# Third buffer for the modulation weights, w_in in three pieces, three of four pooled groups on VectorE

**Profile.** How to read it: one execution, slowest core, us unless ns; L and a number is a source line. 1 busy time by engine, 2 the same in 40 slices (tenths; PEclk the granted TensorE clock), 3 DMA queues, 4 the chain that set the end, 5 groups by cost and what they waited for, 6 DMA issues and landing times.

```text
span 913.0 us, 12916 instructions; the slowest of 8 cores (906.5 to 913.0 us)
## 1 busy us (share of the span) xinstructions
PE 746.7 (82%) x3716; PEld 346.9 (38%) x3716; DVE 556.5 (61%) x821; ACT 449.9 (49%) x846; POOL 297.7 (33%) x350
## 2 busy tenths in 40 slices
PE   0249576857896954857999999999999999999996
PEld 0024222313332324323454545445454544444443
DVE  0023684537789687558888888888888862223222
ACT  1134762726784754447666666666666642111111
POOL 1011294181366294413343434343433330000000
PEclk9967787969876865779999999999999999999998
DMA  9999808823772534476962121212121235443431
GB/s 182 179 196 201 157 8 147 131 75 96 185 168 90 127 92 100 117 154 149 164 109 47 24 47 24 47 24 47 24 47 24 47 60 182 115 116 94 131 100 70
DMA packets 58230, 93.53 MB, mean 102 GB/s; under 512 B 29584, under 2 KB 38172, under 8 KB 57392
## 3 DMA queue, kind: packets, MB, share of 16 engines
q0 software_dynamic: 10544, 35.52, 24.1%
q1 hardware_dynamic: 47064, 55.56, 22.6%
q10 hardware_dynamic: 552, 1.62, 0.6%
HBM read 101.87 MB, written 19.53 MB: 133 GB/s over the span
## 4 chain that ended last, share of the span: by engine, by line
PE 70%; DVE 6%; DMA 6%; issue 6%; ACT 5%; POOL 3%; another core or an unknown queue 1%; SPq 0%; DVEq 0%; ACTq 0%; POOLq 0%
PE ps L538 35%; PE ps L561 17%; PE ps L456 5%; DMA sb_stage<-w_ada 4%; PE ps L501 3%; PE ps L437 3%; PE ps L400 2%; DMA x1scr<-sb_xh 2%; POOL sb_pAB L1314 1%; PE ps L398 1%; PE ps L552 1%; PE ps L470 1%; DVE sb_rt L1114 1%; ACT sb_junk L654 1%
## 5 line engine op out<-in xcount | busy, mean ns | idle before, releaser
L538 PE MATMUL ps<-sb_h2raw,sb_wu 128*128 128x512 bf16 (+1 forms) x1760 | 335.3, 352 | 6.3 <-DVE sb_acc L1163 3.2
L538 PEld LDWEIGHTS ps<-sb_h2raw,sb_wu 128*128 128x128 bf16 x1760 | 165.8, 97 | 175.2 <-issue 9.4
L1385 POOL TENSOR_TENSOR sb_fT<-sb_acc 128x510 bf16<-128x510 f32 (+1 forms) x110 | 122.5, 1113 | 222.6 <-ACT sb_acc L803 173.7
L799 ACT ACTIVATE sb_acc<-ps,sb_beff,sb_vecs 128x510 f32<-128x510 f32 x176 | 133.9, 777 | 76.1 <-PE ps L538 75.4
L1159 DVE SCALAR_TENSOR_TENSOR sb_acc<-ps,sb_vecs,sb_acc 128x510 f32<-128x510 f32 (+1 forms) x220 | 143.1, 668 | 46.4 <-ACT sb_acc L799 46.4
L1163 DVE SCALAR_TENSOR_TENSOR sb_acc<-ps,sb_vecs,sb_acc 128x510 f32<-128x510 f32 (+1 forms) x220 | 136.5, 663 | 0.1
L561 PE MATMUL ps<-sb_wdA,sb_fT 128*128 128x512 bf16 x576 | 126.9, 379 | 0.0
L456 PE MATMUL ps<-sb_hT,sb_w_in_sb 128*128 128x512 bf16 (+1 forms) x320 | 78.6, 416 | 21.0 <-DVE sb_rt L1114 15.7
L1175 DVE SCALAR_TENSOR_TENSOR sb_rt<-ps,sb_stats,sb_G 128x1024 f32<-128x1024 f32 x16 | 20.5, 1284 | 110.6 <-ACT sb_stats L635 110.6
L561 PEld LDWEIGHTS ps<-sb_wdA,sb_fT 128*128 128x128 bf16 x576 | 56.4, 98 | 68.0
L501 PE MATMUL ps<-sb_w_out_sb,sb_mixT 128*128 128x512 bf16 x272 | 71.4, 431 | 11.0 <-ACT sb_mixT L756 9.5
(11 more groups left out here) (155 smaller groups left out, 811.8 us busy)
## 6 DMA issues: line engine op xcount, KB each, us to landing
sb_stage<-w_ada POOLq DMA_DIRECT2D x6, 2048.0 KB, 44.3
sb_wu<-w_up POOLq DMA_DIRECT2D x22, 512.0 KB, 6.3
sb_x1l<-x1scr SPq DMA_DIRECT2D x17, 512.0 KB, 5.2
yp<-sb_x1l SPq DMA_DIRECT2D x16, 512.0 KB, 3.9
sb_xn<-xp SPq DMA_DIRECT2D x11, 512.0 KB, 12.4
sb_wdA<-w_down POOLq DMA_DIRECT2D x1, 4608.0 KB, 33.3
sb_xr<-xp SPq DMA_DIRECT2D x8, 512.0 KB, 7.0
x1scr<-sb_xr SPq DMA_DIRECT2D x8, 512.0 KB, 4.7
```

Of the source, the lines that this page charges most:

```text
L538: ins = pe.matmul(ps[:, 2 * (n % 4) + h, 0:N], lhsT=wu[:, j % 4, kk, h, :], rhs=h2T[:, kk, c0:c0 + N], start=(kk == 0), stop=(kk == 7))
L799: act.activation(out=u_acc(n, h), in_=u_ps(n, h, 0), func=AF.Identity, scale=v_ffn(h, j, 2), bias=bias).then_inc(a_acc, 1)
L1385: g.tensor_tensor(out=fT[:, j, c0:c0 + N], in0=acc[:, n % 3, 0, 0:N], in1=acc[:, n % 3, 1, 0:N], op=ALU.mult).then_inc(g_f, 1)
```

**Starting point.**

| | before |
|---|---|
| time, median of 3 runs | 913.04 us (912.25 to 913.35) |
| the profiled execution | 914.52 us, its slowest core's span 913.0 us |
| spans of the eight cores | 906.5 to 913.0 us |
| PE, DVE, ACT, POOL busy | 82%, 61%, 49%, 33% |
| PE busy in the first 400 us (sum of ten stretches of 40 us) | 247.3 us |
| chain of waits that ended last | PE 70%, DVE 6%, DMA 6%, issue 6%, ACT 5%, POOL 3% |

**Reference program.**

```python
def _layer(x, c, conv_buf, h0, pool_buf, ffn_buf, pos0, ...):
    mod = einsum('bd,de->be', silu(c), w_ada) + b_ada          # w_ada: 1024 x 6144
    sh1, sc1, ga1, sh2, sc2, ga2 = split(mod[:, None, :], 6)
    h = _rms(x, g_pre1) * (1 + sc1) + sh1
    u = einsum('btd,de->bte', h, w_in)                         # 1024 x 1536
    xb, gb, pb = u[..., :512], u[..., 512:1024], u[..., 1024:]
    xc, new_conv = _causal_dwconv(xb, conv_buf, w_conv, b_conv)
    hr, h_last = _rglru(xc, h0, w_a, b_a, w_i, b_i, lam)       # gates, then a scan over time
    lru_out = hr * gelu(gb)
    pz, new_pool = _multiscale_pool(pb, pool_buf, pos0)        # windows 2, 4, 8, 16 for four groups of 128
    pz = (four 128x128 products with w_pool) * pool_scale
    m = einsum('bte,ed->btd', concatenate([lru_out, pz]), w_out)
    x = x + ga1 * _rms(m, g_post1)
    h2 = _rms(x, g_pre2) * (1 + sc2) + sh2
    x = x + ga2 * _rms(conv_ffn(h2), g_post2)                  # w_up, 3 taps, gelu * gate, w_down
```

**Change tried.** The modulation parts use three buffers (0, 1, 2, 0, 1, 0); the third lies where w_out will lie, so w_out is requested after part 2 is used. w_in comes in three pieces of four 128-column groups in the order x0 g0 x1 g1, x2 g2 x3 g3, pooled; `shift_in` and `ev_bin` follow in three pieces. `ada(2)` moves ahead of `Q(1, 0)`, `ada(4)` and `ada(5)` ahead of `W(0, 0)`, with other banks. The pooled sum of group 2 moves from GpSimd to VectorE in all five tiles; group 3 stays on GpSimd. The x rows of tile 1 are requested after the first `Q`, those after them once the first `P` is done.

```diff
@@ -162,6 +162,7 @@
         stage = at("stage", 7936, [128, 2, 8, 1024], BF16)
+        stage2 = at("stage2", 68160, [128, 8, 1024], BF16)
         bada = at("bada", 40960, [12, 512])
@@ -190,8 +191,8 @@
         d_gb = [sem("d_gb%d" % i) for i in range(4)]
-        d_ada = [sem("d_ada%d" % i) for i in range(2)]
-        d_win = [sem("d_win%d" % i) for i in range(2)]
+        d_ada = [sem("d_ada%d" % i) for i in range(3)]
+        d_win = [sem("d_win%d" % i) for i in range(3)]
         d_wg, d_wpool, d_wout = sem("d_wg"), sem("d_wpool"), sem("d_wout")
@@ -276,7 +277,7 @@
-            return (v_pz, 2 * k + g + 1) if g < 2 else (g_pz, 2 * k + g - 1)
+            return (v_pz, 3 * k + g + 1) if g < 3 else (g_pz, k + 1)
@@ -322,7 +323,20 @@
         def ada_bank(pi):
-            return {1: 4, 3: 6, 4: 4, 5: 4}.get(pi, 0)
+            return {1: 4, 2: 6, 4: 4}.get(pi, 0)
+
+
+        ADA_SLOT = (0, 1, 2, 0, 1, 0)
+
+        def ada_slot(pi):
+            return (stage2[:] if ADA_SLOT[pi] == 2 else stage[:, ADA_SLOT[pi]]), d_ada[ADA_SLOT[pi]], 16 * ADA_SLOT[:pi + 1].count(ADA_SLOT[pi])
+
+        def win_at(c):
+
+            return 2 * (c % 4) + c // 4 if c < 8 else c
+
+        def bin_bank(b):
+            return b % 2
@@ -376,19 +390,20 @@
                 need(a_silu, 1)
-                need(d_ada[pi % 2], 16 * (pi // 2 + 1))
+                wada, done, cnt = ada_slot(pi)
+                need(done, cnt)
                 if pi == 2:
+                    need(a_th, 4)
+                elif pi == 3:
                     need(a_T, 8)
-                elif pi == 3:
-                    need(a_th, 4)
                 elif pi == 4:
                 elif pi == 5:
-                    need(v_ada, 5)
+                    need(a_Z, 4)
                 if pi in (1, 4):
                         for k in range(8):
-                            ins = pe.matmul(ps[:, lo, c * 17:(c + 1) * 17], lhsT=stage[:, pi % 2, k, c * 128:(c + 1) * 128], rhs=silu[:, k, :],
+                            ins = pe.matmul(ps[:, lo, c * 17:(c + 1) * 17], lhsT=wada[:, k, c * 128:(c + 1) * 128], rhs=silu[:, k, :],
                                             start=(k == 0), stop=(k == 7))
@@ -397,7 +412,7 @@
                     for k in range(8):
-                        ins = pe.matmul(ps[0:17, lo + half, :], lhsT=silu[:, k, :], rhs=stage[:, pi % 2, k, half * 512:(half + 1) * 512],
+                        ins = pe.matmul(ps[0:17, lo + half, :], lhsT=silu[:, k, :], rhs=wada[:, k, half * 512:(half + 1) * 512],
                                         start=False, stop=(k == 7))
@@ -405,15 +420,18 @@
                 need(d_win[b], 16)
-                for c in ((0, 1, 2, 3, 4, 5, 6, 7), (8, 9, 10, 11))[b]:
+                need(a_T, 4)
+                if b == 2:
+                    need(v_bin, 1)
+                for c in range(4):
                     for k in range(8):
-                        ins = pe.matmul(ps[:, 6 + b, (c % 8) * 17:(c % 8 + 1) * 17], lhsT=w_in_sb[:, c, k, :], rhs=shT[:, k, :], start=(k == 0), stop=(k == 7))
+                        ins = pe.matmul(ps[:, bin_bank(b), c * 17:(c + 1) * 17], lhsT=w_in_sb[:, 4 * b + c, k, :], rhs=shT[:, k, :], start=(k == 0), stop=(k == 7))
                 ins.then_inc(p_bin, 1)
...
                 need(v_oh, 1)
-                need(v_ada, pi + 1)
+                need(v_ada, {0: 1, 2: 4, 3: 4}[pi])
                 need(a_bc, WIDE[pi])
@@ -425,13 +443,15 @@
                 need(a_T, sub(k, i) - 1)
+                if k == 1:
+                    need(v_bin, 3)
                 for c in range(8):
...
                 N = seqs(k)[0]
-                need(d_win[1], 16)
+                need(d_win[2], 16)
                 need(a_gg, 4 * k + 3 + g // 2)
@@ -439,7 +459,7 @@
                 N = seqs(k)[0]
-                need(d_win[0], 16)
+                need(d_win[q // 2], 16)
                 if q < 2:
@@ -453,7 +473,7 @@
                     for kk in range(8):
-                        ins = pe.matmul(ps[:, 2 + 2 * (q % 2) + half, 0:N], lhsT=w_in_sb[:, 4 * half + q, kk, :], rhs=hT[:, kk, 0:N],
+                        ins = pe.matmul(ps[:, 2 + 2 * (q % 2) + half, 0:N], lhsT=w_in_sb[:, win_at(4 * half + q), kk, :], rhs=hT[:, kk, 0:N],
                                         start=(kk == 0), stop=(kk == 7))
@@ -461,11 +481,10 @@
                 pe.wait_ge(g_xcb, 4 * k + q + 1)
-                need(v_bin, 2)
                 need(a_th, 4 * k + q)
                 if k == 1:
-                    need(v_ada, 4)
+                    need(v_ada, 3)
                 for gate in range(2):
@@ -495,6 +514,8 @@
                 if k == 0 and i == 2:
+                    need(v_ada, 5)
+                if k == 0 and i == 3:
                     need(v_ada, 6)
@@ -570,9 +591,10 @@
             Q(0, 1)
-            shift_in(1)
             for k in range(NT):
                 gates(k, 0)
+                if k == 0:
+                    shift_in(1)
                 if k == 1:
@@ -581,7 +603,9 @@
                 gates(k, 2)
-                if k >= 1:
+                if k == 0:
+                    shift_in(2)
+                else:
                     Z(k - 1, 0)
@@ -596,16 +620,16 @@
                         T(1, i)
+                    ada(2)
                     Q(1, 0)
                     Q(1, 1)
-                    ada(2)
                     ada(3)
                     continue
-                W(k - 1, 0)
-                W(k - 1, 1)
                 if k == 1:
                     ada(5)
+                W(k - 1, 0)
+                W(k - 1, 1)
                 W(k - 1, 2)
@@ -708,7 +732,7 @@
                 if k < NPT:
-                    need(v_bin, 1)
+                    need(v_bin, 1 + q // 2)
                     act.activation(out=extc[:, q % 2, 3:3 + TM], in_=ps[:, b, :], func=AF.Identity, bias=bF[:, q, 0:1])
@@ -812,10 +836,10 @@
             act.dma_start(out=sel[:].rearrange("p a b -> p (a b)"), in_=sel_d).then_inc(d_sel, 16)
+            act.dma_start(out=xn[:, 1, :], in_=src_x(0, 1)).then_inc(d_xn[1], 16)
+            act.dma_start(out=x0b[:, 1, :], in_=src_x(0, 3)).then_inc(d_x0[1], 16)
             for r, pi in enumerate((0, 2, 3, 5)):
                 act.dma_start(out=row_of(pi), in_=gvec_d[r:r + 1, :].to_broadcast([17, D])).then_inc(d_gb[r], 16)
-            act.dma_start(out=xn[:, 1, :], in_=src_x(0, 1)).then_inc(d_xn[1], 16)
-            act.dma_start(out=x0b[:, 1, :], in_=src_x(0, 3)).then_inc(d_x0[1], 16)
             def resF_last():
@@ -980,15 +1004,20 @@
                 v.wait_ge(p_bin, b + 1)
-                if b == 1:
-                    v.tensor_copy(out=bF[:, 8:12, :], in_=ps[:, 7, 0:68].rearrange("p (c s) -> p c s", c=4)).then_inc(v_bin, 1)
-                    return
-                c = ch.inc(v.tensor_copy(out=bF[:, 0:8, :], in_=ps[:, 6, 0:136].rearrange("p (c s) -> p c s", c=8)))
+                src = ps[:, bin_bank(b), 0:68]
+                if b == 2:
+                    v.tensor_copy(out=bF[:, 8:12, :], in_=src.rearrange("p (c s) -> p c s", c=4)).then_inc(v_bin, 1)
+                    return
+                need(d_vecs, 16)
+                src = src.rearrange("p (q h s) -> p h q s", q=2, h=2)
+                ch.inc(v.tensor_copy(out=bF[:, 2 * b:2 * b + 2, :], in_=src[:, 0]))
+                c = ch.inc(v.tensor_copy(out=bF[:, 4 + 2 * b:6 + 2 * b, :], in_=src[:, 1]))
                 v.wait_ge(v_ch, c)
                 taps = vecs[:, V_CONV:V_CONV + 24].rearrange("p (q k) -> p q k", k=6)
-                c = ch.inc(v.tensor_tensor(out=dvec[:, 24:28], in0=bF[:, 0:4, 0], in1=taps[:, :, 3], op=ALU.mult))
+                d = dvec[:, 24 + 2 * b:26 + 2 * b]
+                c = ch.inc(v.tensor_tensor(out=d, in0=bF[:, 2 * b:2 * b + 2, 0], in1=taps[:, 2 * b:2 * b + 2, 3], op=ALU.mult))
                 v.wait_ge(v_ch, c)
-                v.tensor_tensor(out=dvec[:, 24:28], in0=dvec[:, 24:28], in1=taps[:, :, 4], op=ALU.add).then_inc(v_bin, 1)
+                v.tensor_tensor(out=d, in0=d, in1=taps[:, 2 * b:2 * b + 2, 4], op=ALU.add).then_inc(v_bin, 1)
@@ -1019,9 +1048,9 @@
                 if g:
-                    need(v_pz, 2 * k + g)
+                    need(v_pz, 3 * k + g)
                 elif k:
-                    need(g_pz, 2 * k)
+                    need(g_pz, k)
                 cur = e3
@@ -1205,14 +1234,13 @@
                         resid(k - 2, 3)
-                    if q == 1 and k == 1:
-                        ev_ada(2)
+                    if q == 0 and k == 1:
                         ev_ada(3)
                         n1(k + 1, 1)
-                    if q == 1 and k == 0:
-                        ev_bin(1)
+                    if q in (0, 3) and k == 0:
+                        ev_bin(1 + q // 3)
                     if q == 2 and k >= 2:
@@ -1223,6 +1251,7 @@
                     btA(k, q)
+                pool_adds(k, 2)
                 if k == 0:
@@ -1231,14 +1260,16 @@
                     n2(k - 2, 3)
+                if k == 1:
```

(36 more changed lines are left out.)

**After the run.** The kernel now needs 3.3% less time.

| | before | after |
|---|---|---|
| time, median of 4 runs | 913.19 us (912.25 to 913.46) | 883.69 us (880.31 to 884.54) |
| ratio of after to before | | 0.9672, 95% interval 0.9646 to 0.9698 |
| the profiled execution | 914.52 us, span 913.0 us | 884.54 us, span 883.0 us |
| median of the eight cores' spans | 908.7 us | 878.7 us |
| POOL busy, DVE busy (us, slowest core) | 297.7, 556.5 | 266.1, 558.6 |

What follows compares the result with a forecast made beforehand. The bound was taken to be a chain through the mixer, up to 400 us, with the FFN behind it only shifting. Terms 9 + 5 + 7 + 2 = 23 us gave 890 us, range 880 to 903 us.

Steps and rivals of the forecast that it cites:

- The start: Tile 0: with half of w_in to land first, `Q(0, 0)` begins near 63, first gates near 73: about 9 us.
- Tile 1: Gates of tile 1: GpSimd loses group 2's sum, `ada(2)` fills TensorE's wait, weight requests take some back: about 5 us.
- Parts 4 and 5 ahead of the output product: Ahead of `W(0, 0)`: TensorE's 9.77 us idle time goes, VectorE's chain stays serial, so 7 us come through.
- Tiles 2 and 3: GpSimd's sums precede the next cast, but VectorE was nearly as late; its added sum fits a wait: about 2 us.
- The other side: Before the first output product: TensorE waits for late w_out and part 5, VectorE's sums add: about 917 us; slower 0.08.
- its likeliest error: A landing time, or a lower granted clock where TensorE now works more densely; no size given.

**Why the prediction came out within its range, and wrong in two of its steps.**

The forecast was 890 us with a range of 880 to 903, and 883.69 us was measured: a gain of 29.5 us where 23 were expected. What the change was said to relieve was relieved, but two terms of the sum were too small, those for parts 4 and 5 and for the later tiles, and a third, for tile 1, came about otherwise than said. In what follows a stretch is the time between the first gate products of two tiles, as the median of the eight cores.

**Main cause.** The largest single part of the gain is the pooled sum of group 2 leaving GpSimd. With that sum alone put back on GpSimd the changed kernel took 901.13 us, 17.4 us more; made alone in the old kernel, the move saved 11.0 us. All the rest of the change, taken as one, is worth as much: it saved 12.1 us without the move, and 18.5 us behind it (902.2 to 883.69 us). The two gains made alone add up to 23.1 us and together they are 29.5, so each needs the other: in the stretch from the gates of tile 1 to those of tile 2 the move alone saved 2.0 us, the rest alone 3.8 us, and both 9.9 us.

**The start: about 9 us, confirmed.** The forecast was that the gates of tile 0 come 9 us earlier because less of w_in has to land; they came 9.0 us earlier in the median of the cores. With the first two pieces of w_in as one transfer again, 4.8 us of it were lost; the rest was not tried alone. Not forecast was that the same tile gives back 3.3 us before the transposes of tile 1; two of the three shift products, 0.96 us each, and a wait of 1.36 us for a cast now stand between its gates.

**Tile 1: about 5 us more; 7.6 us came, and by a way that was not in the forecast.** The forecast added up the relief of GpSimd and part 2 filling a wait of TensorE, less what the weight requests take back. The stretch from the transposes to the gates of tile 1 shrank by 7.6 us. With the sum back on GpSimd, and part 2 still in TensorE's wait, it was 37.0 us, as long as before (36.8), so filling that wait saved nothing by itself. With only the sum moved it was 35.4 us: GpSimd then stood 2.47 and 4.59 us waiting for TensorE's products of parts 2 and 3 before it could request parts 4 and 5, and its cast came at 141.38 although VectorE had the convolution ready at 131.99. In the changed kernel this wait is 3.42 us, for part 2 alone, ahead of the request for w_out. The move of the sum pays here only together with the earlier part 2 and the new places of the requests; which of these two matters more was not tried. Part 2 in its new place, behind transposes that had waited 9.94 us, ran at the half clock, its eight products taking 3.58 us in place of 1.90.

**Parts 4 and 5 ahead of the output product: 7 us, too small.** The stretch to the gates of tile 2 shrank by 9.9 us. With this placement alone undone it was 8.7 us longer, and the kernel took 893.94 us, 10.3 us more (7.0 by the median of the cores' spans). The forecast counted TensorE's idle time of 9.77 us less what VectorE's chain keeps. It missed that the relief of GpSimd shortens the same chain on VectorE: with the sum moved and the placement as before, the idle time was 7.40 us, and without the relief the new placement and the loads were worth only 3.8 us in this stretch. It missed the clock as well. Before the change, part 5 came after that wait and took 10.7 us on the slowest core at a granted clock of 0.50, 1.2 GHz; after it, right behind part 4, 5.7 us at 1.00, 2.4 GHz. That is the largest case: over the eight cores its sixteen large products took 6.2 us before and 5.3 us after in the median. The Trainium skill, in "TensorE: Matmul & The Clock Gate", The HAM clock gate, has the array's clock fall to half after idle time; the trace of that core agrees, with 3.58 us for eight products after the wait and 1.90 us without one. But on six of the eight cores the first eight products took 3.40 to 3.52 us after the change too, with no wait right ahead of them, so the wait is not all that goes with the lower clock.

**Tiles 2 and 3: about 2 us in all, the step that failed.** The forecast said that VectorE was nearly as late there as GpSimd, so that its relief would bring little. VectorE was late, but in good part because of GpSimd. The stretches shrank by 5.1 and 4.4 us. Ahead of the cast of tile 3 VectorE's chain took 24.2 us before and 20.3 us after, four mixes in it 4.85 and 2.48 us. A filler of memsets that held GpSimd for 9.26 us a tile left VectorE's scans at 2.45 us, where the real sum, with group 3's behind it, made them 3.20 and 3.42; it cost 1.3 and 0.8 us in these two stretches, where the sum had cost 4.2 and 2.2. From the first of those scans to the convolution's last tap VectorE took, on one core of each, 19.1 us in the changed kernel, 20.9 beside the memsets and 22.9 beside the real sum, with no wait but 0.17 us at a time for its own results. So VectorE's own stretching is enough to make the cast 1.8 and 3.8 us later, which is near the 1.3 and 4.2 us of that stretch. It isn't shown to be the only cause: in both kernels GpSimd was free for the cast within 0.1 us of VectorE, so it might have been about as late with a fast VectorE. Ahead of tile 1 (5.8 us of 7.8) the larger part was that the cast stands behind the sum in GpSimd's order. The division isn't exact, since the memsets also pushed GpSimd's other sum onto VectorE's mix (5.69 us). The Trainium skill, in "SBUF — State Buffer", Who interferes with whom, says that a VectorE instruction with two SBUF inputs contends with a GpSimd instruction that reads SBUF and not with one that only writes; the scans beside the memsets, 2.45 us, and beside the sum, 3.20 us, agree. A filler of copies agrees far less: it read SBUF, and beside it the scans took 2.45 and 2.51 us and the four mixes 2.94 us against 2.48. The measurement decides: reading SBUF as such did not stretch a scan here, and what in the sum does it stays open.

**The other side did not come.** The feared late landing of w_out and part 5 stayed out: w_out landed 21.7 us after its later request, in place of 62.0, and neither it nor part 5 was waited for. VectorE's added sums cost nothing in total: its busy time rose by 2.1 us of 556.5. The lower granted clock that the forecast called its likeliest error stayed out too: the cores' mean clock was 0.909 before and 0.925 after in the median.

The forecast was 6.3 us too high. The term for tile 1 fell short by 2.6 us; the terms for parts 4 and 5 and for the later tiles, together 9 us, were 19.4 us in the stretches, and the 3.3 us lost in tile 0 and 0.9 us in the FFN took only a part of that back. That the sum came so near owes something to these losses, which no term of it had.

**What to carry to other kernels.**

When two engines look equally late ahead of the same wait, ask first whether one stretches the other: compare the duration of the same operation with and without the other engine at work before calling the relief worthless. Work taken from GpSimd can be nearly free on VectorE, since it shortens what VectorE does at the same time; this was so for two-input operations from SBUF, and not for those that read PSUM, which kept their 1.25 us here. Time freed on an engine that works in order is worth nothing if the next thing in its order waits for someone else: look at what it will stand in front of next, as GpSimd did here for 2.47 and 4.59 us. And a wait of TensorE ahead of a dense block can be paid for twice, in the wait and in the block's clock, as here before the change on every core, where the first eight products behind it took 3.15 to 3.58 us in place of 1.90.

**What the runs showed of the hardware.**

- VectorE's two-input operations on f32 in SBUF were stretched beside GpSimd's sums: four mixes from 2.48 to 4.85 us in tile 2 and 6.10 us in tile 0 of the kernel before, two scans from 2.45 to between 3.19 and 4.00 us; operations of VectorE that read PSUM kept their 1.25 us.
- Memsets on GpSimd, one behind the other for 9.26 us, stretched no scan (2.45 us). Copies of 128x152 f32 hardly did either (2.45 and 2.51 us), although they read SBUF; beside them four mixes took 2.94 us against 2.48; they took 0.66 us each on average, of 0.77 us from one to the next.
- GpSimd's own sum is not always equally long: with both sums on GpSimd the sum of group 2 took 10.4 us in tile 2 (254.33 to 264.71), 8.1 us in tile 0 of the same kernel and 8.8 us in tile 0 of the kernel before. That VectorE's work beside it does this was not tested.
